# RWKV stage of a two-block transformer kernel: PSUM drains on ScalarE, gate product ahead of the scan, output inputs per chunk

### What is the reference?

```python
# xs_* = hn + (shifted hn - hn) * mix_*            six mixed inputs
r, k, v = xs_r @ w_r, xs_k @ w_k, xs_v @ w_v
w = sigmoid(w0 + tanh(xs_w @ w1) @ w2)             # decay: exp(-exp(-0.5) * w)
a = sigmoid(a0 + (xs_a @ a1) @ a2)
g = sigmoid(xs_g @ g1) @ g2                        # gate, two stages
kk = normalize_per_head(k * k_k)
k = k * (1 + (a - 1) * k_a)
y = scan over tokens of S = S * decay - (S kk)(kk a) + v k,  y = S r
y = group_norm_per_head(y) * lnx_g + lnx_b + bonus   # bonus = sum(r*k*r_k) * v
h = h + (y * g) @ w_o
```

### What was edited?

Three things are changed, all in the RWKV time mix.

1. The PSUM drains of `rk_k`, `lora_wa`, `rk_r`, `wa2`, `lora_g` and `rk_v` move from VectorE to ScalarE. Those of `wa2` and `lora_g` apply the sigmoid, and for `wa2` the bias, as they drain, chunk by chunk; the scan of decays starts on each chunk. The scaling by `k_k` and the factor `1 + (a - 1) * k_a` go to ScalarE too. VectorE's work ahead of the scan is reordered, and the spread of `knorm` on TensorE stands ahead of unit 2 of `rk_v` instead of unit 1.
2. The product `g2` moves from behind the group norm to ahead of the token transposes. ScalarE drains it to `gate`. VectorE folds it into `bonus` (with `lnx_b`) in the first half of the scan and `lnx_g` into it in the second; the centred `y` is multiplied with it during the group norm.
3. The spread of the norm's factor (`kden`) goes chunk by chunk, four chunks ahead of `rk_o` and four between the products of its first half unit. VectorE finishes and splits one chunk at a time (two multiplies or adds and the low part). The first two weight units of `rk_o` are rounded earlier.

```diff
-            project("rk_v", T, 0, "m5", between=spread_kk)
+            project("rk_v", T, 0, "m5", between=(2, spread_kk))
...
@@ -898,6 +909,18 @@
                     pe.wait_ge(s_bonc, c - 3)
                 mm(PS[:, 4 + c % 4, 0:T], bo64[:, :], ktmp[:, c, 0:T], start=True, stop=True).then_inc(s_bonm, 1)
 
+            U = U0["g2"]
+            pe.wait_ge(s_lo, 2 * U + 2)
+            pe.wait_ge(s_ghl, 1)
+            for g in range(4):
+                G = G0["g2"] + g
+                pe.wait_ge(s_free, G - 1)
+                for mi in range(2):
+                    for k in range(2):
+                        c = k * D + (2 * g + mi) * 128
+                        last = products(PS[:, bank(G) + mi, 0:T], weights(U, slice(0, 80), slice(c, c + 128)),
+                                        (gh_h[:, k, :], gh_l[:, k, :]), k == 0, k == 1)
+                last.then_inc(*((s_part, 1) if g < 3 else (s_unit, 2)))
...
@@ -1014,7 +1037,7 @@
                     pe.wait_ge(s_gv, c0)
                 else:
                     pe.wait_ge(s_rks, 5)
-                    pe.wait_ge(s_free, G0["rk_v"] + 4)
+                    pe.wait_ge(s_free, G0["g2"] + 4)
...
+
+            def spread_y(c):
+                if c >= 4:
+                    pe.wait_ge(s_gnd, c - 3)
+                for e in range(2):
+                    last = mm(PS[64 * e:64 * e + 64, 4 + c % 4, 0:T], row(2 * c + e, 16, 64), kden[:, :], start=True, stop=True)
                 last.then_inc(s_gnb, 1)
-            pe.wait_ge(s_gnd, 2)
-
-            U = U0["g2"]
-            pe.wait_ge(s_lo, 2 * U + 2)
-            pe.wait_ge(s_ghl, 1)
-            for g in range(4):
-                G = G0["g2"] + g
-                pe.wait_ge(s_free, G - 1)
-                for mi in range(2):
-                    for k in range(2):
-                        c = k * D + (2 * g + mi) * 128
-                        last = products(PS[:, bank(G) + mi, 0:T], weights(U, slice(0, 80), slice(c, c + 128)),
-                                        (gh_h[:, k, :], gh_l[:, k, :]), k == 0, k == 1)
-                last.then_inc(*((s_part, 1) if g < 3 else (s_unit, 2)))
-            project("rk_o", T, 1, "ro")
+            for c in range(4):
+                spread_y(c)
+            project("rk_o", T, 1, "ro", behind=lambda c: spread_y(c + 4) if c < 4 else None)
...
@@ -1863,92 +1875,58 @@
             for x in (K_, A_, W_):
                 step.do(v.memset(x[:, :, T:TP], 0.0))
             step.sync()
-            mix(1, 0)
-            for u in range(2):
-                drain2("rk_k", u, K_[:, 2 * u:2 * u + 2, 0:T])
...
-            mix(2, 1)
-            drain2("rk_k", 3, K_[:, 6:8, 0:T])
-            mix(3, 0)
-            U, G = U0["lora_wa"], G0["lora_wa"]
-            dve.wait_ge(s_unit, 2 * (U + 1))
-            v.tensor_copy(lh[0:64, :], PS[0:64, bank(G), 0:T]).then_inc(s_lhd, 1)
-            v.tensor_copy(lh[64:128, :], PS[64:128, bank(G) + 1, 0:T]).then_inc(s_free, 1)
-            mix(3, 1)
+            v.tensor_scalar(lessk[:, :], vec[:, VEC["k_a"]:VEC["k_a"] + KC], -1.0, 1.0, ALU.mult, ALU.add).then_inc(s_wa, 1)
+            step(v.memset(wst[:, :], 1.0))
+            step(v.memset(wst[:, 0:TP:CH], 0.0))
...
+            for s in (1, 2, 3):
+                mix(s, 0)
+                mix(s, 1)
             dve.wait_ge(s_lhh, 1)
             low(lh_l[:, :], lh[:, :], lh_h[:, :], s_lhl)
...
-            mix(5, 1)
-
-            dve.wait_ge(s_free, G0["rk_k"] + 4)
-            for c in range(KC):
-                v.tensor_scalar(A_[:, c, 0:T], K_[:, c, 0:T], col(VEC["k_k"] + c), -1.0, ALU.mult, ALU.mult).then_inc(s_kk, 1)
-            drain2("rk_r", 3, R_[:, 6:8, 0:T])
+            for s in (4, 5):
+                mix(s, 0)
+                mix(s, 1)
+            dve.wait_ge(s_unit, 2 * U0["wa2"])
             for x in (R_, V_, B_):
                 step.do(v.memset(x[:, :, T:TP], 0.0))
-            step(v.memset(wst[:, :], 1.0))
-            step(v.memset(wst[:, 0:TP:CH], 0.0))
-
-            for m in range(KC):
-                G = G0["wa2"] + m
-                if m < KC - 1:
...
-                else:
-                    dve.wait_ge(s_unit, 2 * (U0["wa2"] + 1))
-                v.tensor_scalar(W_[:, m, 0:T], PS[:, bank(G), 0:T], col(VEC["w0"] + m), None, ALU.add).then_inc(s_wa, 1)
-                v.tensor_scalar(a_g[:, m, :], PS[:, bank(G) + 1, 0:T], col(VEC["a0"] + m), None, ALU.add).then_inc(s_free, 1)
-
-            dve.wait_ge(s_dec, 1)
+            step.sync()
+
             for c in range(KC):
+                dve.wait_ge(s_dec, c + 1)
                 v.tensor_tensor_scan(Wc[:, c, :], wst[:, :], W_[:, c, :], 0.0, ALU.mult, ALU.add).then_inc(s_cum, 1)
+            dve.wait_ge(s_kg, KC)
+            step(v.tensor_tensor(K_[:, :, 0:T], K_[:, :, 0:T], B_[:, :, 0:T], ALU.mult))
             dve.wait_ge(s_kkr, 1)
-            step(v.tensor_scalar(knorm[:, :], knorm[:, :], 1e-12, None, ALU.max))
+            step(v.tensor_scalar(knorm[:, :], knorm[:, :], 1e-12, -1.0, ALU.max, ALU.mult))
             v.reciprocal(knorm[:, :], knorm[:, :]).then_inc(s_kki, 1)
-            U, G = U0["lora_g"], G0["lora_g"]
-            dve.wait_ge(s_unit, 2 * (U + 1))
-            v.tensor_copy(gh[:, :, :], PS[0:80, bank(G):bank(G) + 2, 0:T]).then_inc(s_free, 1)
-
-            dve.wait_ge(s_dec, 2)
-            for c in range(KC):
-                step.do(v.tensor_scalar(B_[:, c, 0:T], a_g[:, c, :], 1.0, col(VEC["k_a"] + c), ALU.subtract, ALU.mult))
-            step.sync()
-            step(v.scalar_tensor_tensor(K_[:, :, 0:T], B_[:, :, 0:T], 1.0, K_[:, :, 0:T], ALU.add, ALU.mult))
-            dve.wait_ge(s_kkm, 1)
+            dve.wait_ge(s_unit, 2 * U0["wa2"])
+            dve.wait_ge(s_free, G0["wa2"])
             for c in range(KC):
                 v.scalar_tensor_tensor(ktmp[:, c, 0:T], R_[:, c, 0:T], col(VEC["r_k"] + c), K_[:, c, 0:T],
                                        ALU.mult, ALU.mult).then_inc(s_rkr, 1)
-            drain2("rk_v", 0, V_[:, 0:2, 0:T])
-            dve.wait_ge(s_dk, 2)
-            v.tensor_copy(wend[:, :, :], Wc[:, :, CH - 1:TP:CH]).then_inc(s_we, 1)
+            for c in range(KC):
+                dve.wait_ge(s_kkb, c + 1)
+                v.tensor_tensor(A_[:, c, 0:T], A_[:, c, 0:T], PS[:, 4 + c % 4, 0:T], ALU.mult).then_inc(s_kkd, 1)
+            dve.wait_ge(s_dk, 1)
             v.tensor_tensor(a_g[:, :, :], a_g[:, :, :], W_[:, :, 0:T], ALU.mult).then_inc(s_rks, 1)
             dve.wait_ge(s_rkr, KC)
             v.tensor_tensor(K_[:, :, :], K_[:, :, :], W_[:, :, :], ALU.mult).then_inc(s_rks, 1)
-            for c in range(KC):
-                dve.wait_ge(s_kkb, c + 1)
-                v.tensor_tensor(A_[:, c, 0:T], A_[:, c, 0:T], PS[:, 4 + c % 4, 0:T], ALU.mult).then_inc(s_kkd, 1)
-            drain2("rk_v", 1, V_[:, 2:4, 0:T])
-            dve.wait_ge(s_rks, 2)
+            dve.wait_ge(s_dk, 2)
+            v.tensor_copy(wend[:, :, :], Wc[:, :, CH - 1:TP:CH]).then_inc(s_we, 1)
+            dve.wait_ge(s_rks, 1)
             dve.wait_ge(s_kkd, KC)
             v.scalar_tensor_tensor(B_[:, :, 0:T], A_[:, :, 0:T], -1.0, a_g[:, :, :], ALU.mult, ALU.mult).then_inc(s_rks, 1)
+            dve.wait_ge(s_unit, 2 * U0["rk_v"])
+            v.tensor_tensor(AR[:, :, :, 1, :], R_[:, :, :].rearrange("p c (b t) -> p c b t", t=BLK),
+                            Wc[:, :, :].rearrange("p c (b t) -> p c b t", t=BLK), ALU.mult).then_inc(s_rks, 1)
 
             a_to = AR[:, :, :, 0, :].rearrange("p c b (g t) -> p (c b) g t", t=CH)
             a_in = A_[:, :, :].rearrange("p c (b g t) -> p (c b) g t", g=3, t=CH)
             decay = Wc[:, :, :].rearrange("p c (b g t) -> p (c b) g t", g=3, t=CH)
             step.do(v.tensor_copy(a_to[:, :, :, 0:1], a_in[:, :, :, 0:1]))
             v.tensor_tensor(a_to[:, :, :, 1:CH], a_in[:, :, :, 1:CH], decay[:, :, :, 0:CH - 1], ALU.mult).then_inc(s_rks, 1)
-            drain2("rk_v", 2, V_[:, 4:6, 0:T])
-            v.tensor_tensor(AR[:, :, :, 1, :], R_[:, :, :].rearrange("p c (b t) -> p c b t", t=BLK),
-                            Wc[:, :, :].rearrange("p c (b t) -> p c b t", t=BLK), ALU.mult).then_inc(s_rks, 1)
             dve.wait_ge(s_ghh, 1)
             low(gh_l[:, :, :], gh[:, :, :], gh_h[:, :, :], s_ghl)
-            drain2("rk_v", 3, V_[:, 6:8, 0:T])
             step.sync()
 
 
...
@@ -1988,7 +1966,16 @@
                     masked_a(c0 + p, sa)
                 if not half:
                     dve.wait_ge(s_bonc, KC)
+                    dve.wait_ge(s_free, G0["rk_v"] + 4)
                     v.tensor_tensor(bonus[:, :, :], bonus[:, :, :], V_[:, :, 0:T], ALU.mult).then_inc(s_bon, 1)
+                    dve.wait_ge(s_bon, 1)
+                    dve.wait_ge(s_free, G0["g2"] + 4)
+                for c in range(KC):
+                    if not half:
+                        step.do(v.scalar_tensor_tensor(bonus[:, c, :], bonus[:, c, :], col(VEC["lnx_b"] + c), gate_of(c),
```

(149 more changed lines are left out.)

9 lines of the change are left out of this document (removed).

### Where does the old version spend its time?

The page is one execution under the profiler, slowest core; times in us unless marked ns, Lnnn a source line. Parts: engine busy times, 40 slices in busy tenths (PEclk is TensorE's granted clock), DMA queues, the critical chain, the costliest instruction groups (busy, mean ns, idle before and its releaser), DMA issues.

```text
span 1719.1 us, 40075 instructions
## 1 busy us (share of the span) xinstructions
PE 1578.2 (92%) x15940; PEld 1495.0 (87%) x15940; DVE 735.1 (43%) x1591; ACT 742.5 (43%) x1226; POOL 1078.3 (63%) x548
## 2 busy tenths in 40 slices
PE   6999958779898999999999988999988999869998
PEld 6999958568887999999999976699978987769998
DVE  4332079975445433223332387643341436443300
ACT  5444435523313444444444432654434534445532
POOL 5777835454403777787778753078867863338896
PEclk9999978788997999999999997999999998889999
DMA  6454523300011444454545532044546642215552
GB/s 237 172 176 146 204 88 105 103 26 2 3 52 52 169 171 163 152 200 170 172 153 172 199 141 74 2 157 173 182 115 189 227 151 98 75 51 194 174 211 80
DMA packets 38778, 231.28 MB, mean 135 GB/s; under 512 B 4511, under 2 KB 7680, under 8 KB 17552
## 3 DMA queue, kind: packets, MB, share of 16 engines
q1 hardware_dynamic: 34560, 225.49, 37.7%
q10 hardware_dynamic: 4112, 4.31, 1.3%
HBM read 227.09 MB, written 2.62 MB: 134 GB/s over the span
## 4 chain that ended last, share of the span: by engine, by line
PE 80%; DVE 12%; issue 5%; POOL 2%; ACT 1%; DMA 0%; SPq 0%; DVEq 0%; POOLq 0%; ACTq 0%
PE PS L746 65%; POOL wlo L700 2%; DVE PS L1854 2%; PE PS L745 2%; DVE xl L1661 1%; PE PS L956 1%; PE PS L963 1%; PE PS L971 1%; DVE score L2100 1%; PE PS L1330 1%; DVE Wc L1910 1%; DVE prnb L2378 1%; ACT whi L2456 1%; PE PS L1306 0%; PE PS L995 0%
## 5 line engine op out<-in xcount | busy, mean ns | idle before, releaser
L700 POOL TENSOR_TENSOR wlo<-raw,whi 128x1024 fp32r<-128x1024 f32 x472 | 1028.9, 2201 | 581.3 <-ACT whi L2456 528.9
L746 PE MATMUL PS<-xh,whi 128*128 128x272 f32 (+1 forms) x2336 | 684.7, 293 | 57.0 <-DVE xl L1661 21.9
L746 PE MATMUL PS<-xl,whi 128*128 128x272 f32 (+1 forms) x2336 | 676.2, 289 | 0.0
L746 PE MATMUL PS<-xh,wlo 128*128 128x272 f32 (+1 forms) x2336 | 675.2, 289 | 0.0
L2456 ACT ACTIVATE whi<-raw 128x1024 fp32r<-128x1024 f32 x472 | 448.8, 982 | 295.9 <-PE PS L746 253.0
L746 PEld LDWEIGHTS PS<-xh,whi 128*128 128x128 f32 x2336 | 449.2, 192 | 68.2 <-issue 39.4
L746 PEld LDWEIGHTS PS<-xl,whi 128*128 128x128 f32 x2336 | 450.5, 193 | 0.3
L746 PEld LDWEIGHTS PS<-xh,wlo 128*128 128x128 f32 x2336 | 450.3, 193 | 0.0
L746 PE MATMUL PS<-hid_h,whi 128*128 128x272 f32 (+1 forms) x960 | 276.1, 288 | 16.9 <-POOL wlo L700 16.9
L746 PE MATMUL PS<-hid_h,wlo 128*128 128x272 f32 (+1 forms) x960 | 275.4, 287 | 0.0
L746 PE MATMUL PS<-hid_l,whi 128*128 128x272 f32 (+1 forms) x960 | 274.5, 286 | 0.0
(11 more groups left out here) (378 smaller groups left out, 1588.4 us busy)
## 6 DMA issues: line engine op xcount, KB each, us to landing
raw<-w_f_in_in SPq DMA_DIRECT2D x88, 1024.0 KB, 4.8
raw<-w_f_dn_in SPq DMA_DIRECT2D x64, 704.0 KB, 4.1
raw<-w_b_ff_in SPq DMA_DIRECT2D x32, 1024.0 KB, 4.8
raw<-w_rk_k_in SPq DMA_DIRECT2D x4, 1024.0 KB, 4.8
raw<-w_rk_r_in SPq DMA_DIRECT2D x4, 1024.0 KB, 4.8
raw<-w_rk_v_in SPq DMA_DIRECT2D x4, 1024.0 KB, 4.8
raw<-w_rk_o_in SPq DMA_DIRECT2D x4, 1024.0 KB, 5.0
raw<-w_at_q_in SPq DMA_DIRECT2D x4, 1024.0 KB, 5.0
```

The lines of the kernel that those rows point to most:

```text
L700: nc.gpsimd.tensor_tensor(wlo[U % SPL][:, part], raw[U % RAW][:, part], whi[U % SPL][:, part].bitcast(F32), ALU.subtract).then_inc(s_lo, 1)
L746: mm(out, a, b, start=start and n == 0, stop=stop and n == 2, **kw)
```

### What were the times without the change?

| | before |
|---|---|
| median of 3 runs | 1724.29 us |
| the profiled execution, its own time | 1720.92 us |
| its span in the profile | 1719.1 us |
| TensorE (PE) busy | 1578.2 us, 92% |
| VectorE (DVE) busy | 735.1 us, 43% |
| ScalarE (ACT) busy | 742.5 us, 43% |
| GpSimd (POOL) busy | 1078.3 us, 63% |
| chain that ended last | PE 80%, DVE 12%, issue 5%, POOL 2%, ACT 1% |
| granted TensorE clock, mean | 0.947 of full speed |

### Faster or slower?

The edit hardly moved the run time (-0.35%).

The changed kernel takes 1712.70 us (median of 20 runs, 1709.71 to 1721.78) against 1720.69 us for the kernel before (20 runs, 1712.83 to 1725.51). The ratio is 0.9965, with a 95% interval of 0.9950 to 0.9979: a gain of 6 us by the ratio, 8 us by the medians, where 21 us were forecast.

A forecast was written before the change was run, and what follows sets the result against it. VectorE was taken to bound the kernel ahead of the scan and to pace the tail. Gains of 10 us ahead and 16 us behind, less 5 us in the scan, gave 21 us, so 1703 us, range 1691 to 1714 us.

The forecast's parts named there:

- VectorE bounds the stretch from 330 to 352 us, and its idle time for TensorE goes: Ahead of the scan: VectorE is busy 21.93 of 22.00 us, and about 16 us of TensorE's idle time should go.
- TensorE is then the limit up to the first transposes, 10 us earlier: Ahead of the scan: about 16 us less idle, 9 us more for g2, 3 us from shorter VectorE work; 10 us earlier.
- The 9 us for the gate's product: Ahead of the scan: TensorE's cost for g2 moved there, taken as 9 us against 11.19 us in the row before.
- The scan is 5 us longer through eight folds on VectorE: Before the inverse: eight added operations take 8.1 us on VectorE, some 3 us fits in slack, so 5 us is charged.
- The price of 1015 ns for a fold: In the scan: each added scalar-tensor-tensor operation on VectorE was priced at 1015 ns, 8.1 us for eight.
- The tail is 16 us shorter, paced by VectorE: Behind the scan: rk_o's first half unit ends around 12 us after the norm's factor, not 29.5 us; 16 us taken.
- The strongest way to the other side, ScalarE's order starving TensorE: Projections and inverse: ScalarE's in-order work delays TensorE and the inverse, giving 1731 us; chance of over 0.2% slower 0.04.
- The four terms: Stretches to first transpose, scan, to norm's factor and to next norm's sum: forecast -10, +5, 0 and -16 us.

### Why was the prediction wrong?

**Direction: right, and the gains lie where they were put. Size: wrong, 6 to 8 us instead of 21.** The main cause of the measured outcome: drains and scalings left VectorE, and the gate's second product left the tail, but ahead of the scan that product waited 4.69 us for an operation at the end of VectorE's list and then ran at 1.2 GHz, 11.23 us instead of 6.03 us. With that one operation of 1.18 us moved forward the kernel took 1704.87 us, a ratio of 0.9924 instead of 0.9965: about half of the missing gain.

**VectorE bounds the stretch from 330 to 352 us, and its idle time for TensorE goes.** Right. TensorE is busy without a break up to 358 us. With VectorE's old work and order put back, the transposes started 11.6 us later in the stage and the kernel was no faster than before (ratio 1.0012).

**TensorE is then the limit up to the first transposes, 10 us earlier.** This is the step that failed: it measured 4.65 us. The 9 us for the gate's product took for granted that its inputs would be there. They were not: its low part was the last entry of VectorE's order, so wait and product took 15.9 us together. VectorE's list as a whole was not to blame. Several of its operations slowed down beside GpSimd's weight operations (two large ones took 4.74 and 4.62 us instead of 2.55 and 2.42 us), others became faster, and the sixteen operations up to the gate's low part took 26.8 us in sum instead of 28.2 us. With the low part early the stretch is 13.3 us shorter than before (158.41 to 145.08), more than forecast.

**The scan is 5 us longer through eight folds on VectorE.** The size was near (7.64 us measured) by luck, and the mechanism wrong. The price of 1015 ns for a fold was the mean of six operations of 0.49 us and two of 2.58 us. The eight folds took 6.0 us of VectorE's time, and that cost nothing: with all sixteen folds left out the scan took 138.30 us against 138.18 us. 3.37 us lie in the state pass, where TensorE stopped for 2.69 us while weight loads filled the DMA engines and then ran at half clock for 6 us; with the loads held back until the pass was over, the pass took 15.13 us instead of 20.45 us. The number of loads does not set it: with two instead of four the stop was 3.79 us. In the kernel with VectorE's old work ahead of the scan the pass was at half clock from its start (21.00 us), which no run explains. About 2 us lie between the first transpose and the inverse (19.32 us against 17.22 us), and they go with the clock. The first transposes ran at a granted clock of 0.50; with the gate's low part early they ran at 0.57 to 0.62 and the stretch took 19.19 us; with VectorE's old work ahead of the scan put back they ran at 1.00, behind the same gate product, and the stretch took 17.2 us. What lowered the clock there stays open. So does the rest, which is no larger than the scatter of the second inverse (19.0 us before, 19.5 to 24.0 us in the kernels with the early gate).

**The tail is 16 us shorter, paced by VectorE.** 12.98 us. The term was mis-sized at both ends. The output projection's first half unit was taken to end 29.5 us behind the norm's factor in the kernel before; it ended 26.7 us behind it, since the projection had started at 18.9 us and not at 25.6 us, where the chain of waits begins to count it. In the changed kernel it was to end at 12 us and ended at 14.6 us: the first chunks were paced by TensorE at 1.2 GHz, 2.08 us each (0.98 for three products, 1.10 for the spread), not by VectorE at 1.3 us. That is 12 us instead of 17. The forecast also gave the overlap too much weight; with the projection held until all inputs were there the tail grew by 0.9 us only. What is left as the saving is that the gate's product (11.19 us) and the passes over the whole tensor are gone from the tail, which no run takes apart.

**The strongest way to the other side, ScalarE's order starving TensorE.** It did not come about: in the changed kernel TensorE waited 2.8 us for a drain of `rk_r`, 1.6 us for those of `wa2` and 2.9 us for a low part of weights, where before it had waited 6.4 us for VectorE's drains of `rk_k` and `rk_r` and 1.6 us for those of `wa2`.

The four terms add to -9.98 us in one profiled execution of each kernel. The 20 runs spread over 12 us each, and the total is known to about 2.5 us. The terms ahead of the scan and behind it repeat within about 1.4 us in kernels with the same program there, the scan within 4 us only.

### What carries over to other kernels?

When a product is moved to fill an engine, look up where in each other engine's fixed order its inputs are made: one short operation at the end of a list can cost its wait and then the clock as well, here 4.69 and 5.20 us for 1.18 us of work, of which 8.7 us came back when it was moved. Price an operation of VectorE by what GpSimd will be doing at its new time, not by the mean of its old row, which may mix short and long times. Look up when a product's first matmul starts: the chain of waits shows only when the last of its inputs let it go on. And hold bulk loads back from a stretch of many small matmuls if nothing needs them yet.

### What did the runs show of the hardware?

- VectorE's operations vary by a factor of two and more with GpSimd's work beside them: in one row of eight equal multiplies six took 0.49 us and two 2.58 us, and a copy of 72 elements a row took 0.22 or 2.42 us in two kernels. The extra time was 1.4 to 2.2 us for short and long operations alike, at most one GpSimd instruction (2.2 us in the mean).
- TensorE stops inside a run of small matmuls with no semaphore to blame. In the state pass the stop was 2.15, 2.69, 2.96 or 3.79 us in different kernels while weight loads filled the DMA engines, 0.22 us without the loads, and 0.23 us under the loads in the kernel whose pass ran at 1.2 GHz. In the inverse of the scan there are stops of 1.1 to 2.4 us where no weight load runs (a DMA share of 0.00 to 0.02 in the three that were read). That its instructions come late is inferred; the profile has an instruction queue among the DMA queues, and in the kernel before, from 396 to 403 us, where TensorE stops for 2.14 us, the only DMA traffic is one packet of it (0.02 MB). The Trainium skill, "Runtime: NRT & Kernel Launch", section "Instruction fetch mechanics", states that each sequencer fetches its instructions by a DMA queue in blocks of 16 KiB and that the cost is mostly hidden. By the first half the trace agrees; by the second it does not here, if these stops are such fetches, and the measurement decides.
- In the state pass the granted clock stayed at 2.4 GHz after the stop of 2.15 us and was 1.2 GHz for about 6 us after those of 2.69 us and more. The length of the stop alone does not decide it: in the inverse of the same kernels stops of 2.04, 2.14 and 2.36 us were followed by 1.2 GHz, and with the drains back on VectorE the pass was at 1.2 GHz from its start without such a stop. What lowers the clock there stays open.
